# Start of a decoder-step kernel: order of the weight, constant and page-table loads, and place of the weight split

## The diff under test

The three constant columns that the row numbers need are loaded from ScalarE's queue, beside the page numbers on SyncE's queue. The row numbers of the first gather are computed apart, once its own page column is in, and those of the other three in a second operation. The waits of the constant loads, of the key weights and of the value weights are gone: they are issued one after another. The second gather waits for its row numbers alone and no longer for the value weights. ScalarE and VectorE split both halves of the weights before they touch the first transposed group.

```diff
--- before.py
+++ after.py
@@ -854,6 +854,7 @@
 
         small_in = sem("small_in")
         pages_in = sem("pages_in")
+        first_page_in = sem("first_page_in")
         phi1_in = sem("phi1_in")
         phi1_b_in = sem("phi1_b_in")
         cmp_in = [sem("cmp_in_even"), sem("cmp_in_odd")]
@@ -901,9 +902,7 @@
             pt = w["page_table"]
             for q in range(4):
                 sp.dma_start(pages_c[:, q:q + 1], bass.AP(pt.tensor, pt.offset + 16 * q, [[1, 16], [0, 8], [1, 1]])
-                             ).then_inc(pages_in, 16)
-            sp.dma_start(cst[:, C_K8:NCONST], w["consts"][:, C_K8:NCONST]).then_inc(pages_in, 16)
-            sp.wait_ge(rows_ready, 1)
+                             ).then_inc(pages_in if q else first_page_in, 16)
             sp.dma_start(cst[:, 0:C_K8], w["consts"][:, 0:C_K8]).then_inc(consts_in, 16)
             for c in range(2):
                 for e in range(2):
@@ -919,7 +918,6 @@
                 row += KA
             for c in range(2):
                 sp.dma_start(phi2[:, c, :], w["w_phi2"][c]).then_inc(small_in, 16)
-            sp.wait_ge(cmp_in[0], 16)
             load_phi(sp, 1, phi1_values_in)
             for c in range(2):
                 sp.wait_ge(phi_ready[c], 1)
@@ -936,10 +934,9 @@
         cmp_rows_dram = w["cache_cmp_kv"].rearrange("n (a s) c h d -> (n a) (s c h d)", s=STRIDE)
 
         def pool_stage0(pool):
-            pool.wait_ge(rows_ready, 1)
             for q in range(4):
-                if q == 1:
-                    pool.wait_ge(phi1_values_in, 32)
+                if q < 2:
+                    pool.wait_ge(rows_ready, q + 1)
                 if q >= 2:
                     pool.wait_ge(turned, 16 * (q - 1))
                 nc.gpsimd.indirect_dma_start(cmp_raw[q % 2][:, 0:STRIDE * ROW], None, cmp_rows_dram,
@@ -1128,13 +1125,11 @@
                 act.wait_ge(phi1_values_in if c else phi1_in, 32)
                 nc.scalar.activation(phi_tiles(phi_hi)[:, :, c, :], phi_tiles(phi_raw)[:, :, c, :], ACT.Copy).then_inc(phi_hi_ready, 1)
 
-            act.wait_ge(rows_ready, 1)
+            act.dma_start(cst[:, C_K8:NCONST], w["consts"][:, C_K8:NCONST]).then_inc(first_page_in, 16)
             load_phi(act, 0, phi1_in)
-            act_turn_hi(act, 0, 1)
             phi(0)
-            act_turn_hi(act, 1, 8)
             phi(1)
-            act_turn_hi(act, 8, 12)
+            act_turn_hi(act, 0, 12)
             for q in range(4):
                 act_gelu_split(act, q, 0)
                 act_turn_hi(act, 16 * q + 12, min(16 * q + 20, 64))
@@ -1160,20 +1155,22 @@
                 dve.wait_ge(params_turned, 3 + 2 * c)
                 nc.vector.tensor_copy(pe_bias[:, c:c + 1], ps[:, 1, 256:257]).then_inc(params_read, 1)
 
-            dve.wait_ge(pages_in, 16 * 5)
-            nc.vector.tensor_scalar(rows_c[:, :], pages_c[:, :], float(PAGE // STRIDE), cst[:, C_K8:C_K8 + 1],
+            dve.wait_ge(first_page_in, 32)
+            nc.vector.tensor_scalar(rows_c[:, 0:1], pages_c[:, 0:1], float(PAGE // STRIDE), cst[:, C_K8:C_K8 + 1],
+                                    ALU.mult, ALU.add).then_inc(rows_ready, 1)
+            dve.wait_ge(pages_in, 16 * 3)
+            nc.vector.tensor_scalar(rows_c[:, 1:4], pages_c[:, 1:4], float(PAGE // STRIDE), cst[:, C_K8:C_K8 + 1],
                                     ALU.mult, ALU.add).then_inc(rows_ready, 1)
             dve.wait_ge(consts_in, 16)
             dve.wait_ge(small_in, N_SMALL)
             dve.wait_ge(params_turned, 1)
             nc.vector.tensor_copy(lnp[:, :], ps[:, 1, 0:76])
             nc.vector.tensor_copy(pe_cols[:, :], ps[:, 1, 128:160]).then_inc(params_read, 1)
-            dve_turn_lo(dve, 0, 1)
             phi(0)
-            dve_turn_lo(dve, 1, 6)
+            phi(1)
+            dve_turn_lo(dve, 0, 6)
             bias_row(0)
             dve_turn_lo(dve, 6, 8)
-            phi(1)
             bias_column(0)
             dve_turn_lo(dve, 8, 14)
             bias_row(1)
@@ -1182,7 +1179,7 @@
             dve_turn_lo(dve, 17, 24)
             for q in range(1, 5):
                 if q == 4:
-                    dve.wait_ge(pages_in, 16 * (5 + NB))
+                    dve.wait_ge(pages_in, 16 * (3 + NB))
                     nc.vector.tensor_scalar(rows_s[:, :], pages_s[:, :], float(PAGE // 8), cst[:, C_K16:C_K16 + 1],
                                             ALU.mult, ALU.add).then_inc(rows_ready, 1)
                     dve_split(dve, 0)
```

## The computation

```python
past_cmp = cache_cmp_kv[page_table].reshape(Bs, past_len, 2, NSA_KV_HEADS, HEAD_DIM)

def compress(rows, cmp_pe, w_phi1, w_phi2):
    ...
    w1 = w_phi1.reshape(CMP_RATIO, CMP_STRIDE, 2, HEAD_DIM, CMP_HIDDEN)
    h = jnp.einsum('lcd,lcde->ce', cmp_pe, w_phi1)[:, None, :]
    for j in range(CMP_RATIO):
        h = h + jnp.einsum('bnschd,scde->bnche', x, w1[j])[:, j:j + n_cmp]
    return jnp.einsum('bnche,ced->bnchd', jax.nn.gelu(h), w_phi2)
```

## Where the time went without the edit

| quantity | value |
|---|---|
| time, median of 3 | 1915.54 us (1911.77 to 1916.83) |
| span of the profiled execution | 1910.6 us |
| its own time | not recorded apart from the span |
| TensorE (PE) busy | 1749.5 us, 92% |
| VectorE (DVE) busy | 820.1 us, 43% |
| ScalarE (ACT) busy | 717.1 us, 38% |
| granted TensorE clock, mean | 0.960 |
| bytes read from HBM | 166.61 MB |

### Profiler output for the unedited kernel

The page is one execution under the profiler, slowest core; times in us unless marked ns, Lnnn a source line. Parts: engine busy times, 40 slices in busy tenths (PEclk is TensorE's granted clock), DMA queues, the critical chain, the costliest instruction groups (busy, mean ns, idle before and its releaser), DMA issues.

```text
span 1910.6 us, 31019 instructions
## 1 busy us (share of the span) xinstructions
PE 1749.5 (92%) x12392; PEld 1542.8 (81%) x12392; DVE 820.1 (43%) x1569; ACT 717.1 (38%) x1367; POOL 451.1 (24%) x508
## 2 busy tenths in 40 slices
PE   3998997898999999989998898788789899999997
PEld 2787996498999999989997565344448899999996
DVE  2897416437322232262113686545443722223225
ACT  2785333335321232233223554444442532123222
POOL 0000233356100012251213110333234710001124
PEclk9999998899999999999998999798899999999999
DMA  7341623322233223323307453100003133322321
GB/s 235 133 157 45 195 82 127 117 67 80 81 95 85 78 88 89 88 67 114 104 13 199 189 220 110 22 1 12 12 1 89 59 96 88 89 88 88 88 66 48
DMA packets 149652, 176.94 MB, mean 93 GB/s; under 512 B 6364, under 2 KB 141672, under 8 KB 146568
## 3 DMA queue, kind: packets, MB, share of 16 engines
q1 hardware_dynamic: 138808, 114.29, 20.3%
q0 software_dynamic: 8656, 60.11, 8.8%
q10 hardware_dynamic: 2080, 1.05, 0.3%
HBM read 166.61 MB, written 15.05 MB: 95 GB/s over the span
## 4 chain that ended last, share of the span: by engine, by line
PE 80%; DVE 11%; ACT 4%; issue 3%; DMA 1%; SPq 0%; POOL 0%; DVEq 0%; ACTq 0%; POOLq 0%; PEldq 0%
PE ps L336 42%; PE ps L317 12%; PE ps L1406 4%; PE ps L497 4%; PE ps L1009 4%; PE ps L1369 2%; DVE resid L614 2%; PE ps L1389 2%; PE ps L965 2%; PE ps L2558 1%; PE ps L2510 1%; DVE w_lo L302 1%; DVE xc_lo L994 1%; DVE rstd L463 1%; DVE x_lo L619 1%
## 5 line engine op out<-in xcount | busy, mean ns | idle before, releaser
L336 PE MATMUL ps<-x_hi,w_hi 128*128 128x272 f32 x1248 | 360.5, 289 | 12.4 <-DVEq L252 6.9
L336 PE MATMUL ps<-x_hi,w_lo 128*128 128x272 f32 x1248 | 359.5, 288 | 0.0
L336 PE MATMUL ps<-x_lo,w_hi 128*128 128x272 f32 x1248 | 358.8, 288 | 0.0
L302 DVE TENSOR_TENSOR w_lo<-w_raw,w_hi 128x2048 fp32r<-128x2048 f32 (+1 forms) x94 | 217.1, 2311 | 207.3 <-ACT w_hi L297 207.0
L336 PE MATMUL ps<-h_lo,w_hi 128*128 128x272 f32 x896 | 258.1, 288 | 0.0
L336 PE MATMUL ps<-h_hi,w_hi 128*128 128x272 f32 x896 | 257.8, 288 | 0.0
L336 PE MATMUL ps<-h_hi,w_lo 128*128 128x272 f32 x896 | 257.3, 287 | 0.0
L336 PEld LDWEIGHTS ps<-x_hi,w_hi 128*128 128x128 f32 x1248 | 235.7, 189 | 15.0 <-DVEq L252 8.4
L297 ACT ACTIVATE w_hi<-w_raw 128x2048 fp32r<-128x2048 f32 (+1 forms) x94 | 177.7, 1891 | 162.6 <-PE ps L336 159.2
L336 PEld LDWEIGHTS ps<-x_lo,w_hi 128*128 128x128 f32 x1248 | 235.8, 189 | 0.0
L336 PEld LDWEIGHTS ps<-x_hi,w_lo 128*128 128x128 f32 x1248 | 235.8, 189 | 0.0
(11 more groups left out here) (403 smaller groups left out, 3396.3 us busy)
## 6 DMA issues: line engine op xcount, KB each, us to landing
w_raw<-in_w_up SPq DMA_DIRECT2D x32, 1024.0 KB, 5.4
w_raw<-in_w_down SPq DMA_DIRECT2D x32, 1024.0 KB, 5.5
out_win_s<-in_cache_win_kv SPq DMA_DIRECT2D x8, 1016.0 KB, 14.8
w_raw<-in_w_in_a SPq DMA_DIRECT2D x7, 1024.0 KB, 5.3
w_raw<-in_w_kv_shared SPq DMA_DIRECT2D x6, 1024.0 KB, 5.1
arena<-in_cache_win_kv POOLq DMA_DIRECT2D x5, 1024.0 KB, 10.1
w_raw<-in_w_mem_kv SPq DMA_DIRECT2D x4, 1024.0 KB, 5.9
w_raw<-in_w_out_a SPq DMA_DIRECT2D x4, 1024.0 KB, 5.3
```

The source lines that it names most:

```text
L302: nc.vector.tensor_tensor(w_lo[:, par, 0:n], w_raw[:, par, 0:n], w_hi[:, par, 0:n].bitcast(F32), ALU.subtract).then_inc(split_ready, 1)
L336: mm = nc.tensor.matmul(ps[:, bank + half, 0:HALF], lhsT, rhs, start=k == 0 and x == 0, stop=k == nk - 1 and x == 2)
```

## On the chip

Change in run time: +0.44%.

The changed kernel takes 1922.43 us (median of 10, 1919.24 to 1927.48), the kernel before 1915.18 us (median of 10) in the same comparison: ratio 1.0044, 95% interval 1.0027 to 1.0061. The change costs about 7 us, or 0.44%, with an interval of 0.27% to 0.61%. The profiled spans are 1917.3 us and 1910.6 us.

The account below looks back on a forecast made before the run. The time was to move with TensorE's first split matmul, held by the value weights: 32 + 1.91 + 2.29, then 1.73, is 37.9 against 36.4 us, 1.5 us later. Forecast 1917 us, range 1910 to 1922.

Parts of the forecast that it names:

- TensorE hardly pauses once its first split matmul has begun, so the time moves with that start.: First 60 us: TensorE works almost without gaps after its start at 36.4 us, so the time moves by as much.
- The row numbers near 4 us, the first gather landed near 22.: Kernel start: row numbers ready near 4 us instead of 7.7, so the first gather lands near 22 instead of 25.
- The second gather follows at once, and both last until about 34 us.: Second gather, 4 MB, no longer waits for the value weights; gathers of 17.2 and 13.6 us last until about 34.
- The value weights at 32 us.: Value weights, 1 MB issued near 11 us into the first gather, were put at 32 us, beside two gathers.
- The small parameters, left out of the sum after the change.: Small loads that, with the gather, held everything until 28.9 us before; the sum for the changed kernel has no term for them.
- The rest of the sum: From value weights to TensorE's start: 1.91 + 2.29 us, then the first group's subtraction of 1.73, giving 37.9 against 36.4.
- The splits ahead of the first group cost something once the value weights are late.: First group: ScalarE and VectorE do nothing for it until the value weights are in and split; start 1.5 us later.
- The other side, 25 us for the value weights and 1909 us in all, if the gathers leave bandwidth.: Opposing case: value weights land at 25 us with the first gather, TensorE begins near 30; no separate chance given.

## Looking back

### Why the prediction was right in direction and too small

The main cause: the change lets the second gather, 4 MB, go out while the small parameters and the value weights are still under way. While a gather is up, its queue and those of the small loads move equal numbers of packets (225 and 225 from 14 to 30 us), a 32 KB row against 0.5 KB or less, so these loads hardly move until the last gather is nearly through. TensorE's first split matmul moves from 36.5 to 45.7 us. With nothing but this gather's old wait put back into the changed kernel, it takes 1912.4 us against 1912.0 before (ratio 1.0005, 0.9991 to 1.0019), and with nothing but the wait taken out of the kernel before it takes 1922.9 (ratio 1.0054, 1.0036 to 1.0072).

- *TensorE hardly pauses once its first split matmul has begun, so the time moves with that start.* Right in the main. The start moved by 9.2 us. The output of the first gather's blocks (16 matmuls of 64 columns) started at 90.1 us instead of 82.8, 7.3 us late, and the median rose by 7.25. Most of the 2 us in between comes back early: the first matmul of the bias (phi_raw with small_rows), which follows a few groups later, started at 54.1 us instead of 46.4, 7.7 us late. The clock fits that. The windows of the kernel before from 37 to 43 us (stretch and its length, then busy time and instructions of PE, PEld, DVE, ACT and POOL, then granted clock, DMA share, GB/s) show the clock at the lower of its two levels, 1.2 GHz, for about 6 us after the start at 36.5, which followed 3.6 us without a matmul:

```profile
37.00:40.00 3.00, 3.00 (x11) 2.35 (x9) 2.87 (x8) 1.76 (x5) 0.26 (x1) 0.50 0.77 240
40.00:43.00 3.00, 3.00 (x13) 2.33 (x11) 2.78 (x7) 1.51 (x4) 0.00 (x0) 0.56 1.06 459
```

  The same of the changed kernel, from 46 to 52 us: here the start is at 45.7, after 7.0 us without one, and the clock is back at 2.4 GHz before 49. Some 3 us less at half the clock give back about 1.5 us, an estimate from these rows:

```profile
46.00:49.00 3.00, 3.00 (x11) 2.33 (x11) 2.89 (x8) 1.70 (x5) 0.00 (x0) 0.56 0.00 0
49.00:52.00 3.00, 3.00 (x18) 2.47 (x17) 2.87 (x8) 2.49 (x7) 0.00 (x0) 1.00 0.00 0
```

- *The row numbers near 4 us, the first gather landed near 22.* Right: 4.4 and 22.9 us. In the kernel before it had landed at 25.9 and not 25. It bought nothing, since the gather was not what TensorE waited for last. With only the earlier issue of the loads and the first gather left of the change, it did not even hold: there the gather took 20.5 us from issue and landed at 25.4.
- *The second gather follows at once, and both last until about 34 us.* Right: it landed at 34.1. It was issued at 12.2 us and not near 6, as its own row numbers waited until 11.7 for the page numbers, which are read as single words while the key weights and constants are on their way.
- *The value weights at 32 us.* This is the step that failed: they landed at 39.7, 7.7 us later. The 32 is about what 20.5 us from an issue near 11 give: the time that half of the key weights had needed beside one gather, carried over as a duration to loads beside two. It put the loads 2 us ahead of the gathers' own end near 34. But that half had landed after its gather, not beside it: issued at 8.7 us, it landed at 29.2, and the gather at 25.9. ScalarE's queue, q10, which carried it, moved 1056 packets from 10 to 16 us, hardly more than the 1024 of the first half. The DMA view of the kernel before, 16 to 24 us, with the gather up (packets, MB, share of 16 engines; q0 carries the gathers, q1 SyncE's loads):

```profile
q0 software_dynamic: 96, 3.15, 93.1%
q10 hardware_dynamic: 96, 0.05, 2.0%
q1 hardware_dynamic: 96, 0.01, 1.1%
```

  And 24 to 30 us, as it ends:

```profile
q10 hardware_dynamic: 928, 0.47, 47.3%
```

  So nearly the whole second half moved once the gather's rows were through, and the landing is to be counted from there. In the changed kernel, 14 to 30 us:

```profile
q0 software_dynamic: 225, 6.85, 99.7%
q1 hardware_dynamic: 225, 0.05, 1.4%
```

  And 30 to 43 us:

```profile
q1 hardware_dynamic: 2372, 1.12, 55.6%
```

  The two loads of the value weights have 2048 packets of 0.5 KB, and the small parameters stand ahead of them on q1. So all of them were still to come at 30 us, and they took until 39.7. Their issue, at 13.5 us and not near 11, mattered little against that. The rest of the sum held: 1.91 + 2.29 + 1.73 from the value weights to the start are 5.9 us, measured 6.0. With the second gather's old wait put back, the same sum from 30.8 gives 36.7, measured 36.8.
- *The small parameters, left out of the sum after the change.* They should have been in it. They stand on the same queue and came at 34.7 us. Where the splits were put back in their old places behind them, they came at 37.7 and TensorE started at 45.3, no better: both loads stand behind the gathers, and in these two kernels one or the other of them sets a start near 45 us.
- *The splits ahead of the first group cost something once the value weights are late.* By themselves little: with the second gather's wait in place the new order starts TensorE at 36.8 us and the old one at 35.8, and the times are 1912.4 and 1910.2 us. Each kernel's ten runs spread over 7 to 8 us, so a difference in time between the two is not shown.
- *The other side, 25 us for the value weights and 1909 us in all, if the gathers leave bandwidth.* No run came near: even with only the first gather beside them they landed at 30.8.

The time came out above the top of the range, 1922, by 0.4 us, and a slowdown beyond 0.3% had been given a chance of 0.17. The direction was right for its reason: the gathers do hold the value weights back. The size was not, since the sum let them land before the gathers had ended.

### What to carry to other kernels

A wait that keeps a large gather back until the small loads have landed is worth something: look, in the queue counts of a stretch, at how many packets each queue moves, and not only at the bandwidth. Here the queue with 32 KB packets left each queue with packets of 0.5 KB or less 1 to 2% of the engines' time, so what is wanted first must have moved most of its bytes before the gather's data begin: of two equal loads issued 0.8 us apart ahead of a gather's data, the first landed in 7.3 us and the second in 20.5. To forecast such a load, do not carry over its time from issue to landing; take the end of the gathers and add what its own packets need. An earlier issue need not carry through: with nothing else changed, 3.3 us earlier at the first gather's issue became 0.5 us at its landing and 0.7 us at TensorE.

### What the runs showed of the hardware

- Queues that share the DMA engines moved equal numbers of packets while a gather was up, whatever their size: 225 and 225 in 16 us with two queues, 39, 39 and 39 in 3 us with three. The gathers moved 0.43 MB/us meanwhile, 13 rows of 32 KB in a microsecond.
- An issue of a load can itself block: the second of the value weights' two DMA instructions took 14.6 us on SyncE's queue under two gathers, 5.1 us under one gather, and 0.6 to 0.7 us where the gather had landed before. SyncE's timeline shows nothing else in that time.
- Where small parameters stand behind gathers, their landing was less steady: 34.7 and 37.7 us in two kernels whose loads are the same. In the second of them the second gather landed 1.5 us later too. What sets it was not tried.
- A row of a gather can slow down as the gather ends: four last rows took some 2.4 us each beside a queue of small packets, against 1.2 us in mid-gather (estimates from the engines' shares and the bytes). What sets it was not tried either.
